# The last projection of a two-layer trunk: three pairs of PSUM banks and split buffers in turn, and a last tile in column halves

## What was changed

For the last projection (`l = 1`) three pairs of banks (3-4, 5-6, 0-1) and three pairs of split buffers are used in turn, so every wait on tile t-2 becomes a wait on tile t-3. The third pair of split buffers takes memory of `WX` and `rope_q`. The prompt's tile, the last one, signals after each half of 512 columns: gate, add and square are done per half, with two partial sums of squares that GpSimd joins, and norm and store are done per half too. The first projection (`l = 0`) keeps two pairs.

```diff
+        y_sl[1].append([split(WX_r[:, :], KT), split(rope_q_r[:, :], KT)])
...
+        def out_bank(l, t):
+
+            return (3, 5, 0)[t % 3] if l else 2 * (t % 2)
...
-            for t in range(NT):
+            for t in range(PROMPT):
                 sp.wait_ge(out_ready, t + 1)
-                dst = T["y_prompt"] if t == PROMPT else T["y_sample"][t * P:(t + 1) * P, :]
-                sp.dma_start(dst, xo[:, t, :]).then_inc(st_out, 16)
-            sp.wait_ge(st_out, 16 * NT)
+                sp.dma_start(T["y_sample"][t * P:(t + 1) * P, :], xo[:, t, :]).then_inc(st_out, 16)
+            for n in range(2):
+                a = slice(512 * n, 512 * (n + 1))
+                sp.wait_ge(out_ready, NT + n)
+                sp.dma_start(T["y_prompt"][:, a], xo[:, PROMPT, a]).then_inc(st_out, 16)
+            sp.wait_ge(st_out, 16 * (NT + 1))
...
             def out_at(l, t, j):
-                return bank[:, 3 * l + 2 * (t % 2) + j, :]
+                return bank[:, out_bank(l, t) + j, :]
...
-                return nc.tensor.matmul(out_at(l, t, j), y_sl[l][t % 2][a][:, k, :], w[l][k][:, j * 512:(j + 1) * 512],
+                return nc.tensor.matmul(out_at(l, t, j), y_sl[l][t % (2 + l)][a][:, k, :], w[l][k][:, j * 512:(j + 1) * 512],
...
                 for t in range(1 + l, NT):
-                    if t >= 2:
-                        pe.wait_ge(g_add, NT * l + t - 1)
-                        pe.wait_ge(x_sq, NT * (l + 1) + t - 1)
+                    if t >= 2 + l:
+                        pe.wait_ge(g_add, NT * l + t - 1 - l)
+                        pe.wait_ge(x_sq, NT * (l + 1) + t - 1 - l)
                     pe.wait_ge(y_los, (NT + 2) * l + t + 3)
                     for j in range(2):
                         for k in range(KT):
                             for a, w in ((0, wo_hi), (0, wo_lo), (1, wo_hi)):
                                 last = out_pass(l, t, j, k, a, w)
-                    last.then_inc(g_mm, 1)
+                        if j or (l and t == PROMPT):
+                            last.then_inc(g_mm, 1)
...
                 def y_hi(t):
-                    if t >= 2:
-                        act.wait_ge(g_mm, NT * l + t - 1)
+                    if t >= 2 + l:
+                        act.wait_ge(g_mm, NT * l + t - 1 - l)
                     y_split_hi(l, t, 0, KT)
...
+                    b = out_bank(l, t)
+                    if l and t == PROMPT:
+                        for j in range(2):
+                            act.wait_ge(g_add, NT + t + 1 + j)
+                            nc.scalar.activation(bank[:, b + j, :], xo[:, t, 512 * j:512 * (j + 1)], ACT.Square,
+                                                 accum_out=ssq[:, 3 * NT - j:3 * NT - j + 1]).then_inc(x_sq, 1)
+                        continue
                     act.wait_ge(g_add, NT * l + t + 1)
-
-                    b = 3 * l + 2 * (t % 2)
                     square(l + 1, t, split((xr[t % 4], xo[:, t, :])[l], 2), bank[:, b:b + 2, :])
...
+                parts = 2 if t == PROMPT else 1
+                for n in range(parts):
+                    a = slice(D // parts * n, D // parts * (n + 1))
+                    stt(xo[:, t, a], xo[:, t, a], rstd[:, 2 * NT + t:2 * NT + t + 1], fgb[:, a], ALU.mult, ALU.mult).then_inc(out_ready, 1)
...
                 def y_lo(t):
-                    if t >= 2:
-                        dve.wait_ge(g_mm, NT * l + t - 1)
+                    if t >= 2 + l:
+                        dve.wait_ge(g_mm, NT * l + t - 1 - l)
...
+                    b = out_bank(l, t)
+                    if l and t == PROMPT:
+                        for j in range(2):
+                            a = slice(512 * j, 512 * (j + 1))
+                            dve.wait_ge(g_mm, NT + t + 1 + j)
+                            link(tt_(bank[:, b + j, :], bank[:, b + j, :], gateb[:, grp, a], ALU.mult))
+                            tt_(x[:, a], x[:, a], bank[:, b + j, :], ALU.add).then_inc(g_add, 1)
+                        continue
                     dve.wait_ge(g_mm, NT * l + t + 1)
-                    b = 3 * l + 2 * (t % 2)
...
-            row_norms(2)
+            row_norms(2, PROMPT)
+            first, second, norm = (m[:, a:a + 1] for m, a in ((ssq, 3 * NT), (ssq, 3 * NT - 1), (rstd, 3 * NT - 1)))
+            pool.wait_ge(x_sq, 3 * NT)
+            link(nc.gpsimd.tensor_scalar(first, first, 1.0 / D, EPS, ALU.mult, ALU.add))
+            pool.wait_ge(x_sq, 3 * NT + 1)
+            link(nc.gpsimd.tensor_scalar(second, second, 1.0 / D, first, ALU.mult, ALU.add))
+            nc.gpsimd.tensor_tensor(norm, second, half_neg[:, 0:1], ALU.pow).then_inc(x_rs, 1)
```

More of the change, by code:

```diff
@@ L123, in build @@
         rope_t = split(LATS[:, 1536:2048], 2)
-        rope_q = sb("rope_q", LS)
+        rope_q, rope_q_r = sb("rope_q", LS, True)
         kro = split(sb("kro", 10 * ROPE)[:, :], 10)
@@ L133, in build @@
         tpi = split(sb("tpi", 2 * P)[:, :], 2)
-        ssq = sb("ssq", 3 * NT)
+        ssq = sb("ssq", 3 * NT + 1)
         rstd = sb("rstd", 3 * NT)
@@ L1187, in y_split_hi @@
             def y_split_hi(l, t, k0, k1):
-                nc.scalar.copy(y_sl[l][t % 2][0][:, k0:k1, :], y_in[l][:, k0:k1, t * P:(t + 1) * P]).then_inc(y_his, 1)
+                nc.scalar.copy(y_sl[l][t % (2 + l)][0][:, k0:k1, :], y_in[l][:, k0:k1, t * P:(t + 1) * P]).then_inc(y_his, 1)
             def out_his(l):
                 def y_hi(t):
-                    if t >= 2:
-                        act.wait_ge(g_mm, NT * l + t - 1)
+                    if t >= 2 + l:
+                        act.wait_ge(g_mm, NT * l + t - 1 - l)
                     y_split_hi(l, t, 0, KT)
@@ L1885, in y_split_lo @@
                 dve.wait_ge(y_his, his)
-                hi, lo = (m[:, k0:k1, :] for m in y_sl[l][t % 2])
+                hi, lo = (m[:, k0:k1, :] for m in y_sl[l][t % (2 + l)])
                 tt_(lo, y_in[l][:, k0:k1, t * P:(t + 1) * P], hi.bitcast(F32), ALU.subtract).then_inc(y_los, 1)
@@ L1908, in final_norm @@
                 dve.wait_ge(x_rs, 2 * NT + t + 1)
-                stt(xo[:, t, :], xo[:, t, :], rstd[:, 2 * NT + t:2 * NT + t + 1], fgb, ALU.mult, ALU.mult).then_inc(out_ready, 1)
+                parts = 2 if t == PROMPT else 1
+                for n in range(parts):
+                    a = slice(D // parts * n, D // parts * (n + 1))
+                    stt(xo[:, t, a], xo[:, t, a], rstd[:, 2 * NT + t:2 * NT + t + 1], fgb[:, a], ALU.mult, ALU.mult).then_inc(out_ready, 1)
             def out_los(l):
                 def y_lo(t):
-                    if t >= 2:
-                        dve.wait_ge(g_mm, NT * l + t - 1)
+                    if t >= 2 + l:
+                        dve.wait_ge(g_mm, NT * l + t - 1 - l)
                     y_split_lo(l, t, 0, KT, (NT + 2) * l + t + 3)
@@ L2036, in inverse_root, with row_norms @@
                 return nc.gpsimd.tensor_tensor(dst, src, half_neg[:, 0:width], ALU.pow)
-            def row_norms(l):
-                for t in range(NT):
+            def row_norms(l, tiles=NT):
+                for t in range(tiles):
                     a = NT * l + t
```

## The computation

```python
def odd_mixer(h, w_in, fnet_w, w_out):
    ...
    return (y * jax.nn.silu(g)) @ w_out

def reference(...):
    for i in range(DEPTH):
        ...
            yp = odd_mixer(hp, w_in_o[j], fnet_w[j], w_out_o[j])
            ys = odd_mixer(hs, w_in_o[j], fnet_w[j], w_out_o[j])
        xp = xp + gt_p * yp
        xs = xs + gt_s * ys
    y_prompt = rmsnorm(xp, final_g)
    y_sample = rmsnorm(xs, final_g)
```

## The kernel as it stood

| what | value |
|---|---|
| timed, median of 3 runs | 1389.2 us (1386.69 to 1389.61) |
| span of the profiled execution | 1385.6 us |
| TensorE busy, whole span | 1311.4 us (95%) |
| VectorE / ScalarE / GpSimd busy | 693.8 / 409.6 / 216.8 us |
| mean granted TensorE clock, whole span | 0.976 |
| last projection's matmuls, tiles 2 to 8 | 336 matmuls, from 1296.64 us on |
| norm of the prompt's tile ends, its store is issued | about 1381.9 us |
| store of the prompt's tile (512 KB), issue to landing | 3.0 us |

### One profiled run, no edit

How to read it: one execution, slowest core, us unless ns; L and a number is a source line. 1 busy time by engine, 2 the same in 40 slices (tenths; PEclk the granted TensorE clock), 3 DMA queues, 4 the chain that set the end, 5 groups by cost and what they waited for, 6 DMA issues and landing times.

```text
span 1385.6 us, 17399 instructions
## 1 busy us (share of the span) xinstructions
PE 1311.4 (95%) x6680; PEld 1028.3 (74%) x6680; DVE 693.8 (50%) x995; ACT 409.6 (30%) x724; POOL 216.8 (16%) x163
## 2 busy tenths in 40 slices
PE   6697999999999998989999999999999999999897
PEld 2597999999993345655555555478899999998685
DVE  4712323222224379776788887855423332236443
ACT  2813112121213212334444444535442111114111
POOL 1411100000001300005555545600000000000000
PEclk8799999999999999999999999999999999999999
DMA  8311233333333002240000000032121101005211
GB/s 363 132 52 35 91 110 133 115 133 115 123 132 122 0 31 98 70 144 6 7 24 6 23 0 17 16 112 92 61 90 33 32 32 32 32 33 195 108 46 61
DMA packets 30014, 105.95 MB, mean 76 GB/s; under 512 B 3691, under 2 KB 7983, under 8 KB 26640
## 3 DMA queue, kind: packets, MB, share of 16 engines
q1 hardware_dynamic: 28240, 98.25, 19.6%
q10 hardware_dynamic: 1728, 7.08, 1.3%
HBM read 88.61 MB, written 16.66 MB: 76 GB/s over the span
## 4 chain that ended last, share of the span: by engine, by line
PE 80%; DVE 10%; issue 3%; DMA 3%; ACT 2%; POOL 1%; SPq 0%; DVEq 0%; PEld 0%; POOLq 0%; ACTq 0%; PEldq 0%
PE bank L546 43%; PE bank L1006 14%; PE bank L875 6%; PE bank L900 4%; PE bank L768 2%; DVE amax_part L1785 2%; DMA SCR<-x_sample_in 2%; PE bank L856 2%; PE bank L1077 2%; PE bank L557 1%; PE bank L834 1%; DVE amax_part L1787 1%; PE bank L711 1%; POOL ssq L2035 1%; PE bank L911 1%
## 5 line engine op out<-in xcount | busy, mean ns | idle before, releaser
L546 PE MATMUL bank<-H_r,WR_r 128*128 128x384 f32 x1728 | 353.0, 336 | 1.4 <-DVE H_r L1953 1.2
L546 PEld LDWEIGHTS bank<-H_r,WR_r 128*128 128x128 f32 x1728 | 302.7, 188 | 6.2 <-issue 4.3
L546 PE MATMUL bank<-H_r,SCR_r 128*128 128x384 f32 x480 | 161.2, 336 | 0.0
L2089 POOL TENSOR_TENSOR fw<-fw,SCR 128x1024 f32<-128x1024 f32 x54 | 131.2, 2429 | 65.5 <-ACT SCR L1409 64.8
L1409 ACT ACTIVATE SCR<-bank 128x512 f32<-128x512 f32 x144 | 83.3, 597 | 107.3 <-PE bank L875 80.2
L1006 PE MATMUL bank<-H_r,WR_r 128*128 128x512 f32 x432 | 101.4, 397 | 5.4 <-ACT bank L1140 5.4
L2035 POOL TENSOR_SCALAR ssq<-ssq 128x1 f32<-128x1 f32 (+1 forms) x36 | 16.0, 445 | 570.4 <-ACT bank L1140 471.4
L546 PE MATMUL bank<-H_r,WX_r 128*128 128x384 f32 x384 | 100.1, 342 | 3.3 <-PEq L645 3.3
L1006 PEld LDWEIGHTS bank<-H_r,WR_r 128*128 128x128 f32 x432 | 82.8, 192 | 23.7 <-issue 6.2
L1589 DVE SCALAR_TENSOR_TENSOR SCR<-bank,col,SCR 128x766 f32<-128x766 f32 (+1 forms) x96 | 43.0, 511 | 107.7 <-ACT SCR L1288 106.3
L546 PEld LDWEIGHTS bank<-H_r,SCR_r 128*128 128x128 f32 x480 | 90.7, 189 | 0.0
(11 more groups left out here) (311 smaller groups left out, 2091.2 us busy)
## 6 DMA issues: line engine op xcount, KB each, us to landing
WR<-w_mod_in SPq DMA_DIRECT2D x16, 1024.0 KB, 6.8
SCR<-w_in_in SPq DMA_DIRECT2D x20, 512.0 KB, 3.3
H<-w_mod_in SPq DMA_DIRECT2D x4, 2048.0 KB, 14.4
SCR<-x_sample_in SPq DMA_DIRECT2D x16, 512.0 KB, 14.6
WR<-w_io_in SPq DMA_DIRECT2D x16, 512.0 KB, 3.4
sp_rows<-SCR SPq DMA_DIRECT2D x9, 512.0 KB, 2.6
KV<-sp_rows SPq DMA_DIRECT2D x9, 512.0 KB, 7.2
H<-w_oe_in SPq DMA_DIRECT2D x2, 2048.0 KB, 12.1
```

Source lines behind the costliest of these rows:

```text
L546: last = nc.tensor.matmul(out, l, r, start=(n == 0), stop=(n == len(pairs) - 1))
L2089: ptt(p_acc, pT[0] if kt == 1 else p_acc, pT[kt % 3], ALU.add).then_inc(p_added, 1)
```

## On the chip

Faster: a run takes 0.68% less time than it did.

The changed kernel takes 1378.3 us (median; 1377.8 to 1379.8) where the kernel before took 1388.4 us (1386.7 to 1389.6) beside it. The ratio is 0.9932, with a 95% interval from 0.9920 to 0.9945, so it is 7.6 to 11.1 us faster. The span of the profiled execution fell from 1385.6 to 1376.0 us.

The account below looks back on a forecast made before the run. The prediction took TensorE to set the last projection's time, with a serial tail behind the last matmul. It summed 5.4 + 2.6 + 1.6 + 0.4 = 10.0 us, so 1389.2 - 10.0 = 1379.2 us, between 1375.5 and 1383.0.

Parts of the forecast that it names:

- The pause: Before tile 2 of the last projection: TensorE's 5.41 us standstill behind tile 0's serial chain is removed, 5.4 us saved.
- The clock behind the pause: Start of tile 2: 17 matmuls at granted clock 0.50 then 0.60 return to the later rate, 2.6 us back.
- later tiles gain nothing: Tiles after tile 2: no gain, as their split, gate and square already took well under one tile's 11 us.
- The end: Behind the last matmul: halves save 1.6 us in gate, add and square, and 0.4 us in norm and store.
- The rival that was named: Last projection: unrested clock stays at 0.50 to 0.60 longer, 100 more slow matmuls cost 15 us, near 1394; slower 0.02.
- an unchanged low spell: Start of tile 2: the low clock stays as long as before, giving a time near 1382 us; no separate chance.

## Afterwards

### Why the prediction was right

**The main cause.** TensorE stood still for 5.41 us between tiles 1 and 2 of the last projection, behind a chain that ran one step at a time after tile 0's product: split the operand of tile 2, gate, add and square tile 0. With three pairs of banks and of split buffers in turn it no longer stands still at all. The rotation alone, without the column halves, took 1380.3 us beside 1388.5 (95% interval of the ratio 0.9933 to 0.9960), 8.2 us less, where the whole change saved 10.1. The column halves alone took 1386.9 beside 1388.5 (interval 0.9977 to 0.9996), 1.7 us less.

**The pause, 5.4 us expected.** It is gone entirely: tile 2 starts at 1291.16 us, directly behind tile 1, where it started at 1296.64. Both things that were made threefold are needed for this, since their steps stood in series. With the banks of the changed kernel put back to two pairs the pause was 3.20 us (gate, add and square remain), with the split buffers put back to two pairs 1.78 us (the split remains). The sum, 4.98, is near the whole.

**The clock behind the pause, 2.6 us expected.** Before, the granted clock stood at 0.50 (the 1.2 GHz level) in the 3.4 us after the pause and at a mean of 0.60 in the next 3.0; after the change it is 1.00 throughout. The prediction took this low clock to follow from TensorE's standing still. That was shown by filling the pause with 22 matmuls whose results nothing reads: tile 2 still waited for the square of tile 0, but the clock stayed at 1.00, the 336 matmuls of tiles 2 to 8 took 76.4 us instead of 79.2, and the whole kernel was 2.7 us faster (interval of the ratio 0.9971 to 0.9989) for doing more work. The Trainium skill says of this, in "TensorE: Matmul & The Clock Gate", Part 1: "the default state is throttled, and activity releases the throttle." The trace agrees: activity alone, useless as it was, kept the clock at 1.00.

**What this term missed, 0.5 us.** In the changed kernel the 336 matmuls take 77.0 us and not 76.4, so it gives back 2.2 us where 2.7 were to be had. Tiles whose split operands lie in the third pair of buffers take 11.10 us, the others 10.88, all at a clock of 1.00. With the third pair of split buffers taken out and the three pairs of banks kept, the 336 took 76.5 us; with the third pair of banks taken out and the buffers kept, a tile in the third pair of buffers still took 11.10. So the loss goes with those buffers and not with the banks. The two halves of this pair lie in two separate places of the memory, the other pairs in one; whether that is the reason was not tried. The prediction said that later tiles gain nothing, and had no term for a loss.

**The end, 1.6 us for gate, add and square and 0.4 us for norm and store.** From the last matmul to the end of the span it was 9.8 us and is 7.9. Gate, add and square went from 1.24 + 1.23 + 1.03 = 3.50 us to 0.71 + 0.70 + 0.60 = 2.01, so 1.5 us saved: a half costs 57 to 58% of a whole. The norm in two pieces costs 0.75 + 0.66 = 1.41 us instead of 1.28, and the store of 256 KB lands in 2.4 us where that of 512 KB took 3.0; together 0.5 us. From the end of the square to the start of the norm, where GpSimd now joins two partial sums, it is 1.29 us instead of 1.14, so about 1.9 of these 2.0 us are left. The Trainium skill, "DMA: Bandwidth & Descriptors", section "Anatomy of one DMA", gives a fixed part of about 2.0 us and the bytes at 436 GB/s for a DMA on GpSimd's path, while SyncE issues these stores; by that rate, halving these bytes is worth an estimated 0.6 us. The two stores here differ by as much, 3.0 against 2.4 us.

**The sum.** By the trace, 5.4 + 2.2 + 1.9 = 9.5 us of the 9.6 by which the span fell; by the timed runs 10.1, with an interval of 7.6 to 11.1. The prediction's 10.0 us were right to half a microsecond in each term, not only in the sum. That the total agrees with the timed runs to 0.1 us is luck: the clock term was 0.4 us too large, and the interval is 3.5 us wide.

**The rival that was named.** A clock that falls for longer because TensorE no longer rests, the strongest way to the slower side, did not come: from tile 2 to the last tile the granted clock is 1.00. Its price was also added up wrongly: 100 slow matmuls more than the 17 that ran slowly in the kernel before cost 15 us on top of the 1382 us named for an unchanged low spell, which is near 1397 us and not 1394.

### What to carry to other kernels

When an engine that sets the time stands still, look at the granted clock of the stretch behind the pause as well: here the pause of 5.4 us had cost about 8, and a third of that could have been had back by matmuls that do nothing useful. Where the steps in a pause run in series over several shared resources, each resource made deeper removes its own steps alone. From the start of the projection to the end, and beside the kernel with the column halves alone, the third bank pair by itself brought 6.2 us, the third split pair by itself 2.6, and both 7.6. The bank pair's share is the larger for two reasons: it took 3.6 us out of the pause where the split pair took 2.2, and the 1.8 us that it left did not bring the low clock, while the 3.2 us left by the split pair did. The finish of the last tile can be halved when its steps are wide operations behind the last matmul, but a half costs more than half of a whole (57 to 58% here), and the halves brought 1.7 us in all.

### What the runs showed of the hardware that was not expected

- After a pause of 5.4 us the granted clock fell (0.50 and 0.60 in the two stretches behind it), and after one of 3.2 us too, for a shorter time (0.58, then 0.91, then 1.00). After pauses of 1.8 and 0.4 us, in the same place of the program, it stayed at 1.00. Each is read from one profiled execution of its kernel.
- Matmuls of one shape at a full granted clock were not equally fast: a tile of 48 took 11.10 us with its stationary operands in one pair of buffers and 10.88 us in the others, 0.2 us per tile. The reason stays open.
- The work ahead of the last projection was the same in all seven profiled executions, but the projection began between 1268.9 and 1271.4 us. A difference of one or two microseconds at the end of such a kernel is better read from the start of the stretch that was changed.
